# Low parts of twenty weight tiles made by GpSimd instead of VectorE, in a two-block transformer kernel

**Trace summary.** One profiled execution on the slowest core, in us unless ns is written; L12 is line 12 of the kernel. 1 busy time (PEld: TensorE's weight loads), 2 busy tenths in 40 slices (PEclk: granted clock), 3 DMA queues, 4 the chain that ended last, 5 costly groups with the idle time before them and its releaser, 6 DMA issues.

```text
span 1726.7 us, 22932 instructions
## 1 busy us (share of the span) xinstructions
PE 1708.4 (99%) x9281; PEld 1453.3 (84%) x9281; DVE 1191.1 (69%) x1400; ACT 919.9 (53%) x1076; POOL 169.9 (10%) x119
## 2 busy tenths in 40 slices
PE   8999999999999999999999999999999999999998
PEld 7888888888888888888888889888888888988886
DVE  6877666688677765755557686676675768667666
ACT  6665544465575554444455446545455544654444
POOL 2200000025253320000030000000003000000000
PEclk9999999999999999999999999999999999999999
DMA  8546555554535436555564564455556456445552
GB/s 286 194 141 219 180 188 193 195 167 152 188 117 188 166 123 207 185 193 195 178 222 157 198 220 147 147 195 187 179 176 212 156 197 220 147 159 195 187 179 98
DMA packets 160937, 312.13 MB, mean 181 GB/s; under 512 B 5739, under 2 KB 53360, under 8 KB 159808
## 3 DMA queue, kind: packets, MB, share of 16 engines
q1 hardware_dynamic: 158672, 299.33, 51.2%
q0 software_dynamic: 2160, 11.34, 1.8%
HBM read 304.35 MB, written 6.29 MB: 180 GB/s over the span
## 4 chain that ended last, share of the span: by engine, by line
PE 93%; DVE 4%; ACT 1%; issue 1%; DMA 0%; SPq 0%; DVEq 0%; ACTq 0%
PE ps L494 18%; PE ps L496 18%; PE ps L495 18%; PE ps L719 16%; PE ps L723 8%; PE ps L454 4%; PE ps L690 2%; PE ps L691 2%; PE ps L692 2%; DVE wlo L1592 1%; PE ps L628 1%; PE ps L652 1%; ACT whi L1029 1%; DVE nat L2131 1%; DVE wide L2123 0%
## 5 line engine op out<-in xcount | busy, mean ns | idle before, releaser
L1592 DVE TENSOR_TENSOR wlo<-raw,whi 128x2048 fp32r<-128x2048 f32 x278 | 636.3, 2298 | 315.5 <-ACT whi L1029 315.1
L1029 ACT ACTIVATE whi<-raw 128x2048 fp32r<-128x2048 f32 x278 | 529.4, 1913 | 294.7 <-PE ps L496 202.1
L494 PE MATMUL ps<-whi,hT_hi 128*128 128x512 f32 x880 | 346.3, 394 | 1.3 <-DVE hT_lo L2262 0.8
L496 PE MATMUL ps<-whi,hT_lo 128*128 128x512 f32 x880 | 343.5, 390 | 0.0
L495 PE MATMUL ps<-wlo,hT_hi 128*128 128x512 f32 x880 | 343.3, 390 | 0.0
L719 PE MATMUL ps<-h_both,whi 128*128 128x512 f32 x1216 | 331.6, 394 | 0.0
L494 PE MATMUL ps<-whi,h_both 128*128 128x512 f32 (+1 forms) x640 | 250.0, 391 | 1.5 <-DVE h_both L1617 0.8
L496 PE MATMUL ps<-whi,h_both 128*128 128x512 f32 (+1 forms) x640 | 246.2, 385 | 0.0
L495 PE MATMUL ps<-wlo,h_both 128*128 128x512 f32 (+1 forms) x640 | 245.8, 384 | 0.0
L719 PEld LDWEIGHTS ps<-h_both,whi 128*128 128x128 f32 x1216 | 210.2, 189 | 29.9
L723 PEld LDWEIGHTS ps<-h_both,wlo 128*128 128x128 f32 x1216 | 186.4, 189 | 25.7
(11 more groups left out here) (265 smaller groups left out, 1764.1 us busy)
## 6 DMA issues: line engine op xcount, KB each, us to landing
raw<-in_w_in SPq DMA_DIRECT2D x46, 1024.0 KB, 5.1
raw<-in_w SPq DMA_DIRECT2D x88, 512.0 KB, 4.6
raw<-in_m_w_up SPq DMA_DIRECT2D x32, 1024.0 KB, 5.3
raw<-in_m_w_down SPq DMA_DIRECT2D x32, 1024.0 KB, 4.9
raw<-in_kv_w SPq DMA_DIRECT2D x24, 1024.0 KB, 5.1
raw<-in_w SPq DMA_DIRECT2D x22, 1024.0 KB, 5.8
raw<-in_b_w_q SPq DMA_DIRECT2D x12, 1024.0 KB, 5.1
raw<-in_a_w_qkv SPq DMA_DIRECT2D x11, 1024.0 KB, 6.1
```

The source lines that it names most:

```text
L494: pe.matmul(acc, xh, wh, start=start and k == 0, stop=False)
L496: ins = pe.matmul(acc, xl, wh, start=False, stop=stop and k == kc - 1)
L1029: sc.activation(whi[:, m % SPLIT, :], raw[:, m % RAW, :], CP).then_inc(*mark("hi_ready", ("hi", m)))
L1592: vec.tensor_tensor(wlo[:, m % SPLIT, :], raw[:, m % RAW, :], whi[:, m % SPLIT, :], ALU.subtract).then_inc(*mark("lo_ready", ("lo", m)))
```

**Old kernel.**

- median of three runs: 1728.55 us
- the profiled execution: 1728.5 us, its span 1726.7 us
- TensorE busy: 1708.4 us
- VectorE busy: 1191.1 us
- ScalarE busy: 919.9 us
- GpSimd busy: 169.9 us
- VectorE, low parts of weights (line 1592): 278 of 2298 ns on average, 636.3 us
- ScalarE, high parts of weights (line 1029): 278 of 1913 ns on average, 529.4 us

**Task.**

```
h = rmsnorm(x, norm_ffn[l])
x = x + (silu(h @ w1[l]) * (h @ w3[l])) @ w2[l]      # w1, w3: 1024 x 2816, w2: 2816 x 1024
```

**Change tried.** The low parts of D_0 to D_9 of both layers, 20 tiles, are written by GpSimd. VectorE's `split` leaves these tiles out. TensorE's wait and that of SyncE's queue stay as they are, but the event now comes from GpSimd's own semaphore. D_10 stays on VectorE. On GpSimd the ten subtractions stand behind the cross-attention's roots of the same layer, in the second layer also behind the transfer of the final gain; each waits for its tile to have landed and for its high part.

```diff
         same = {}
+        pool_tiles = []
...
                 turned_at["xa end", l], turned_at["xa chunks", l], turned_at["xa tile", l] = c.tu, c.ch, c.m - 1
 
+                pool_tiles.extend(c.m + 3 * j + 1 for j in range(1, NG))
                 up_apart(UP_FIRST, tx[v + 2], lambda: x_half(v + 2, 1))
...
             def split(m):
 
-                if m >= NT:
+                if m >= NT or m in pool_tiles:
                     return
                 dve.wait_ge(*at("landed", m))
                 dve.wait_ge(*at("hi", m))
...
                 g_.tensor_scalar(rst[:, 6:8], rst[:, 4:6], -1.0, 0.0, ALU.mult, ALU.add).then_inc(*mark("xroots", ("xroot", l)))
-            pool.wait_ge(*at("x", VMIX[L2 - 1] + 2, T - 1, 1))
-            pool.dma_start(gfin, a["final_norm_2"].partition_broadcast(P)).then_inc(*mark("final_gain_loaded", ("gfin",), 16))
+                if l == L2 - 1:
+                    pool.wait_ge(*at("x", VMIX[L2 - 1] + 2, T - 1, 1))
+                    pool.dma_start(gfin, a["final_norm_2"].partition_broadcast(P)).then_inc(*mark("final_gain_loaded", ("gfin",), 16))
+                for m in pool_tiles[l * (NG - 1):(l + 1) * (NG - 1)]:
+                    pool.wait_ge(*at("landed", m))
+                    pool.wait_ge(*at("hi", m))
+                    g_.tensor_tensor(wlo[:, m % SPLIT, :], raw[:, m % RAW, :], whi[:, m % SPLIT, :], ALU.subtract).then_inc(
+                        *mark("lo_ready_pool", ("lo", m)))
```

**After the run.** The kernel needs nearly the same time, 0.16% more.

| | before | after |
|---|---|---|
| median | 1728.41 us (1728.08 to 1728.84, 20 runs) | 1731.13 us (1730.95 to 1731.51, 20 runs) |
| the profiled execution | 1728.5 us, span 1726.7 us | 1730.97 us, span 1728.9 us |

The ratio of the runs is 1.0016, 95% interval 1.001 to 1.0022: the change makes the kernel 2.7 us slower. The forecast was 1731.0 us.

A forecast was written before the change was run, and what follows sets the result against it. TensorE was taken as the bound, with 1.1 us idle in the feed-forward stretches. Per layer 1.0 us at D_0 plus 0.25 us at B_2, two layers 2.5 us, on 1728.5 us gave 1731.0 us; range 1729.2 to 1738 us.

The forecast's parts named there:

- GpSimd's piece: One low-part subtraction of 2048 columns on GpSimd: 4.6 us, from a line through two lengths; VectorE takes 2.29 us.
- Exclusion: VectorE and GpSimd lock each other out: held VectorE piece ends 2.2 us after GpSimd's, held GpSimd piece 4.5 after VectorE's.
- The steady step: Feed-forward steps after the first ones: 16.7 us each, cost 0 while GpSimd's held piece is under 5.4 us.
- lo(A): VectorE's low part of weight tile A: in the steady step held until GpSimd ends, taking 2.8 to 2.9 us.
- The prediction's price for such a piece (13 us): Rival: a 5.9 us GpSimd piece puts each step 0.4 us over, 13 us in all; 26% for pieces over 5.1 us.
- the case forecast: Main case: exclusion holds and GpSimd's piece takes 4.4 to 5.1 us, giving 1730.6 to 1732.0 us; chance 56%.
- D_0: Weight tile in each layer's first step: its low part comes later from GpSimd, so TensorE starts it 1.0 us late.
- B_2: Weight tile after D_0: its low part on VectorE comes late, costing TensorE 0.25 us more; sign, a 0.2 to 0.3 us wait.
- The chain through lo(A_2): First step: this VectorE low part is held until 1558.97, ends at 1561.2, and the sums begin 2.3 us later.
- The end: End of each layer's loop: D_10 stays with VectorE, the second sum keeps its start, the last wait stays as it is.
- The sum: Whole kernel: 1.25 us per layer, 2.5 us for two layers, all else 0, giving 1731.0 us.
- the ring: Steady loop of low parts, sums, sigmoid and next high part: longer than 16.7 us once GpSimd's piece is over 5.5 us.

The follow-up runs named there:

- e3: Against the changed kernel: GpSimd makes the low parts of tiles A_2 to A_10 instead, VectorE all of D and B; 1728.51 us, ratio 1.0001.
- e1: Against the changed kernel: D_0 goes back to VectorE in both layers, D_1 to D_9 stay on GpSimd (18 pieces); 1728.55 us, ratio 1.0001.
- e7: Against the changed kernel: GpSimd makes the low parts of D_1 to D_9 and A_2 to A_10, 36 pieces; 1729.19 us, ratio 1.0004.
- e5: Changed kernel with an extra 512-column GpSimd subtraction, waited for, in front of each of the 20 pieces; 1746.03 us, ratio 1.0101.
- e2: Against the changed kernel: only D_0 of each layer is on GpSimd (2 pieces); 1730.82 us, ratio 1.0014.
- e4: Against the changed kernel: GpSimd makes the low parts of B_2 to B_10 instead of those of D, 18 pieces; 1744.35 us, ratio 1.0091.
- e8: As e5, but the last GpSimd piece of each layer, for D_9, has the plain length; 1741.40 us, ratio 1.0077.

**Why the prediction was right, step by step.**

- **GpSimd's piece.** 4.60 us at D_0, forecast 4.6 from the line through two lengths. The upper bounds of 5.2 to 7.4 us, scaled from rows with a fixed share in them, were too high. The Trainium skill (GPSIMD Engine Reference, Performance versus the Vector engine) has 4497 ns; the measured 4600 ns decides.
- **Exclusion.** Forecast 2.2 us behind GpSimd's end and 4.5 us behind VectorE's; measured 2.15 and 4.50. How far it reaches is shown by e3.
- **The steady step.** Forecast free below 5.4 us, and it is (16.69 us in after, e1 and e7). lo(A) took 2.66 us where I had put 2.8 to 2.9. e5 crossed the threshold by 0.46 us and the step grew by 0.43. The prediction's price for such a piece (13 us) was too low even so, by the larger steps and the longer last wait in e5 and by the clock behind it, which it put at nothing; the case forecast doesn't depend on it.
- **D_0.** Forecast 1.0 us late, measured 1.14: its load comes 24.74 us behind that of A_0, before 23.60. GpSimd began 0.06 us later than VectorE would have, and TensorE's load followed 0.12 us after its end instead of 0.06.
- **B_2.** Forecast 0.25 us, measured 0.10 (D_0 to D_1 16.79 us in the first layer and 16.78 in the second, instead of 16.69). The wait of 0.2 to 0.3 us at B_2 that the prediction named as a sign is therefore not in the list of waits. The chain through lo(A_2) ran as worked out: lo(B_2) ends at 1571.26, and TensorE, 1.14 us late by now, wanted it at 1569.09 + 0.98 + 1.14 = 1571.21 (in this execution the second layer's feed-forward starts 0.98 us later than before, and the first one's had started 0.15 us earlier). What D_0 took more, B_2 took less, because this chain and not D_0 fixes the sum: 1.24 us per layer against 1.25.
- **The end.** Last wait 0.80 us before and after.
- **The sum.** Over all runs the span's median went from 1726.6 to 1729.05 us: 2.45 against a forecast of 2.5. That the full time came within 0.13 us of the forecast is in part luck: the kernel before was 0.1 us faster here than the 1728.5 us that the sum started from, and some 0.3 us outside the span, which it didn't have, were added.

**Left open.** The part of the time outside the span is 1.8 us before (1.74 to 1.84 in all executions) and 2.1 us after (2.04 to 2.15), so 0.3 of the 2.7 us lie outside the span. e2, with the same span, has 1.8, e1, e3 and e4 have 1.9. It hardly varies between the runs of one program, and no run here shows what makes it.

**What to carry to other kernels.**

Before moving work to an idle but slower engine, look for the turn at which the loop has no turn before it: the cost of 20 moved pieces lay in the 2 at the loops' starts, and leaving these where they were (e1) made the rest free. In the steady loop compare the longer piece with the slack of the ring that it lies on, including what two engines hold each other up; under the slack nothing is paid, and over it the excess is paid at every turn. And relieving an engine for which the bound hardly waits wins nothing, whether by 20 pieces or by 36.

**What the runs showed of the hardware.**

- Rounding to fp32r costs GpSimd nothing that shows: 4.60 us for 128x2048 lies on the line through rows that write plain float32, and 128x512 with the rounding took 1.29 us, the plain row's 1292 ns.
- A tensor-tensor instruction of VectorE with one input in PSUM runs at full speed inside one of GpSimd's (0.69 us, e3), one with two SBUF inputs stands still, and the profile counts the standing as busy (16.7 us in after).
- After an idle time of 2.0 to 2.2 us TensorE's granted clock can fall to 0.50 (1.2 GHz) for some eight matmuls, which costs 1.6 us if nothing later takes it up (e5). It did so in three of the six such waits in the two profiled executions read here (e5: both last waits; e8: the first D_0).
- TensorE's load follows the end of the piece that it waited for after 0.05 to 0.06 us, GpSimd's (e4, at B) as well as VectorE's (after, at B_2 and at the last wait). At D_0 it is 0.12 us behind GpSimd's piece (after, e2, e5). So the 0.12 belongs to that place and not to GpSimd; what makes it there is not shown.
